# Gate-exponent products in both partition halves, and attention evictions moved from ScalarE to VectorE

## The diff under test

Four things. (1) The rows `asp` and `Asp` and the selection matrix are held twice, in partitions 0 to 63 and 64 to 127 (two DMA copies per layer fill the upper half of the rows), and the exponent products for bank 0 use the lower half and those for bank 1 the upper half, in turns. (2) The attention's transposed tiles inside the attention stage (kind `at`, 8 per layer) are evicted by VectorE, in the same unit or the next, instead of by ScalarE two units later. (3) The small Fourier groups `fp` get other places, and the assumed holding times of `slab` and `at` change. (4) Three row computations come one unit earlier, and the decay's exponentials are split over two units.

```diff
-HOLD = {..., "slab": 0.6, "at": 1.6, ...}
+HOLD = {..., "slab": 2.0, "at": 1.2, ...}
@@ _attention_sides
         if n < 3:
             early += [("vo", (9 + n,), 0), ("vo", (9 + n,), 1)]
-    early += [("fp", (0, c), None) for c in range(2)]
+            early.append(("fp", (n // 2, n % 2), None))
     for nt in range(NT):
         early += [("cv", (0, nt), 0), ("cv", (0, nt), 1)]
-        if nt < 2:
-            early.append(("fp", (1, nt), None))
+        if nt == 0:
+            early.append(("fp", (1, 1), None))
@@
-           22: "a1", ..., 28: "w0", 29: "w1", 30: "A1", ...}
+           22: "a1", ..., 27: "w0", 28: "w1", 30: "A1", ...}
-W_AT = 31
+W_AT = [30, 32]
@@ _attention_tasks
+            if it.kind == "at":
+                put(dve, u if UNITS[u][1] == 0 else u + 1, ("at", it))
+                continue
@@ sp_program
+            sp.wait_ge(self.g_as, l + 1)
+            for rows in (self.asp, self.Asp):
+                sp.dma_start(out=rows[64:128, :], in_=rows[0:64, :]).then_inc(self.d_as, 16)
@@ exponents
             for b in range(2):
                 pe.matmul(banks[b][:], lhsT=self.identb[:], rhs=self.maskb[:]...)
-                for d, t in enumerate(st["tiles"]):
-                    tok = slice(t * 128, (t + 1) * 128)
+            half = [slice(0, 64), slice(64, 128)]
+            for d, t in enumerate(st["tiles"]):
+                tok = slice(t * 128, (t + 1) * 128)
+                for b in range(2):
                     r = d * 4 + b
-                    pe.matmul(banks[b][:, d * 256:(d + 1) * 256], lhsT=self.asp[0:64, tok], rhs=one[:, r:r + 3:2, :], ...)
-                    for p in range(2):
-                        c0 = (2 * d + p) * 128
-                        mm = pe.matmul(banks[b][:, c0:c0 + 128], lhsT=neg[:, r + 2 * p, :], rhs=self.Asp[0:64, tok], ...)
+                    pe.matmul(banks[b][:, d * 256:(d + 1) * 256], lhsT=self.asp[half[b], tok], rhs=self.sel[half[b], 0, r:r + 3:2, :], ...)
+                for p in range(2):
+                    c0 = (2 * d + p) * 128
+                    for b in range(2):
+                        mm = pe.matmul(banks[b][:, c0:c0 + 128], lhsT=self.sel[half[b], 1, d * 4 + b + 2 * p, :],
+                                       rhs=self.Asp[half[b], tok], ...)
@@ dve_side
+        elif kind == "at":
+            tile = AITEMS[4 * it.args[0]]["q0"] // 128 + it.args[1]
+            dve.wait_ge(self.s_full[it.bank], it.n + 1)
+            dve.tensor_copy(out=self.attnT[:, :, tile * 128:(tile + 1) * 128],
+                            in_=bank[:].bitcast(BF16)...[:, 0:4, :]).then_inc(self.s_free[it.bank], 1)
```

More of the change, by code:

```diff
@@ L143 @@
 SLAB_SLOT = [1, 1, 1, 3, 4, 3, 4, 3, 4, 3]
-HOLD = {"ab": 1.6, "vo": 1.9, "fe": 1.6, "fo": 2.4, "fp": 1.3, "cv": 3.4, "gf": 1.6, "pf": 1.0, "slab": 0.6, "at": 1.6, "tr": 1.9,
+HOLD = {"ab": 1.6, "vo": 1.9, "fe": 1.6, "fo": 2.4, "fp": 1.3, "cv": 3.4, "gf": 1.6, "pf": 1.0, "slab": 2.0, "at": 1.2, "tr": 1.9,
         "kt": 2.0}
@@ L224 @@
 ROWS_AT = {8: "min", 9: "logf", 10: "sum0", 11: "sum1", 12: "sum2", 14: "a", 15: "max0", 16: "max1", 19: "max2", 21: "negm",
-           22: "a1", 23: "a2", 24: "a3", 25: "a4", 28: "w0", 29: "w1", 30: "A1", 32: "A2", 33: "A3", 34: "A4"}
+           22: "a1", 23: "a2", 24: "a3", 25: "a4", 27: "w0", 28: "w1", 30: "A1", 32: "A2", 33: "A3", 34: "A4"}
 TR_AT = 23
-W_AT = 31
+W_AT = [30, 32]
 P_SIDE, A_SIDE, A_TAIL, M_SIDE = [], [], [], []
@@ L387, in declare_io @@
         self.c_mask = self.din("c_mask", [128, 2, 128])
-        self.c_sel = self.din("c_sel", [64, 2, 8, 128])
+        self.c_sel = self.din("c_sel", [128, 2, 8, 128])
         self.c_bd = self.din("c_bd", [128, 256])
@@ L414, in memory @@
         self.maskb = persist("maskb", [128, 2, 128], BF16)
-        self.sel = persist("sel", [64, 2, 8, 128], BF16)
+        self.sel = persist("sel", [128, 2, 8, 128], BF16)
         self.bd = persist("bd", [128, 256], BF16)
@@ L479, in memory @@
         self.sigom = at("sigom", X + 18560, [128, 12, 256], BF16)
-        self.asp = at("asp", X + 24704, [64, T], BF16)
-        self.Asp = at("Asp", X + 27776, [64, T], BF16)
+        self.asp = at("asp", X + 24704, [128, T], BF16)
+        self.Asp = at("Asp", X + 27776, [128, T], BF16)
         self.t1 = at("t1", X + 30848, [64, T], F32)
@@ L572, in semaphores @@
         self.g_mf, self.g_w0, self.g_wi, self.g_as = sem("g_mf"), sem("g_w0"), sem("g_wi"), sem("g_as")
+        self.d_as = sem("d_as")
         self.k_e, self.k_wk, self.k_w, self.k_q = sem("k_e"), sem("k_wk"), sem("k_w"), sem("k_q")
@@ L657, in sp_program @@
                     self.d_om, 16)
-            sp.wait_ge(self.g_wi, l + 1)
+            sp.wait_ge(self.g_wi, 2 * (l + 1))
             for d in range(2):
                 sp.dma_start(out=self.wsc[d], in_=self.t1[32 * d:32 * d + 4, :]).then_inc(self.d_ws, 16)
+            sp.wait_ge(self.g_as, l + 1)
+            for rows in (self.asp, self.Asp):
+                sp.dma_start(out=rows[64:128, :], in_=rows[0:64, :]).then_inc(self.d_as, 16)
             for n in range(NPART):
@@ L1149, in pe_side @@
             c, p = it.args[0], 0 if it.kind == "fe" else 4
+            if c == 0 and half in (0, None):
+                self.pe_channels(pe, l, range(4 + p, 8 + p))
             if (it.kind, c) == ("fe", 0) and half in (0, None):
@@ L1160, in pe_side @@
                 pe.wait_ge(self.d_dft, 16)
+                self.pe_channels(pe, l, range(4))
             for n in range(4):
@@ L1166, in pe_side, with pe_channels @@
             mm.then_inc(self.s_full[it.bank], 1)
+    def pe_channels(self, pe, l, tiles):
+        for t in tiles:
+            ab = the(l, "ab", t)
+            pe.wait_ge(self.s_free[ab.bank], ab.n + 1)
     def pe_attention(self, pe, l):
@@ L1223, in pe_mcore @@
         pe.wait_ge(self.d_mask, 16)
-        one, neg = self.sel[0:64, 0, :, :], self.sel[0:64, 1, :, :]
         def exponents(i):
@@ L1236, in exponents @@
                           start=True, stop=False, skip_group_check=True)
-                for d, t in enumerate(st["tiles"]):
-                    tok = slice(t * 128, (t + 1) * 128)
+            half = [slice(0, 64), slice(64, 128)]
+            for d, t in enumerate(st["tiles"]):
+                tok = slice(t * 128, (t + 1) * 128)
+                for b in range(2):
                     r = d * 4 + b
-                    pe.matmul(banks[b][:, d * 256:(d + 1) * 256], lhsT=self.asp[0:64, tok], rhs=one[:, r:r + 3:2, :],
+                    pe.matmul(banks[b][:, d * 256:(d + 1) * 256], lhsT=self.asp[half[b], tok], rhs=self.sel[half[b], 0, r:r + 3:2, :],
                               start=False, stop=False, skip_group_check=True)
-                    for p in range(2):
-                        c0 = (2 * d + p) * 128
-                        mm = pe.matmul(banks[b][:, c0:c0 + 128], lhsT=neg[:, r + 2 * p, :], rhs=self.Asp[0:64, tok],
-                                       start=False, stop=(d == 1 and p == 1), skip_group_check=True)
+                for p in range(2):
+                    c0 = (2 * d + p) * 128
+                    for b in range(2):
+                        mm = pe.matmul(banks[b][:, c0:c0 + 128], lhsT=self.sel[half[b], 1, d * 4 + b + 2 * p, :],
+                                       rhs=self.Asp[half[b], tok], start=False, stop=(d == 1 and p == 1), skip_group_check=True)
             mm.then_inc(self.k_e, 1)
@@ L1308, in pe_mcore @@
         pe.wait_ge(self.a_ex, NU * (l + 1))
-        pe.wait_ge(self.g_as, l + 1)
+        pe.wait_ge(self.d_as, 32 * (l + 1))
         exponents(0)
@@ L1619, in act_attention @@
                 self.act_logf(act, l, u)
-            if u == W_AT:
-                self.act_decay(act, l)
+            if u in W_AT:
+                self.act_decay(act, l, W_AT.index(u))
             for what in A_TASKS[l][0].get(u, []):
@@ L1635, in act_logf, with act_decay @@
             act.activation(out=self.t1[:], in_=self.t1[:], func=AF.Ln, bias=self.pv[0:64, PV_ONE:PV_ONE + 1]).then_inc(self.g_ln, 1)
-    def act_decay(self, act, l):
+    def act_decay(self, act, l, d):
         act.wait_ge(self.g_w0, l + 1)
         v = self.t1[:].rearrange("p (t x) -> p t x", x=128)
[L1641 to L1644, removed]
+        r, tiles = ((0, slice(1, 4, 2)), (32, slice(0, 3, 2)))[d]
+        act.activation(out=v[r:r + 4, tiles, :], in_=v[r:r + 4, tiles, :], func=AF.Exp)
+        act.activation(out=v[r:r + 4, 4:12, :], in_=v[r:r + 4, 4:12, :], func=AF.Exp).then_inc(self.g_wi, 1)
     def act_side(self, act, l, kind, *args):
@@ L2030, in dve_side @@
                 self.s_free[it.bank], 1)
+        elif kind == "at":
+            tile = AITEMS[4 * it.args[0]]["q0"] // 128 + it.args[1]
+            dve.wait_ge(self.s_full[it.bank], it.n + 1)
+            dve.tensor_copy(out=self.attnT[:, :, tile * 128:(tile + 1) * 128],
+                            in_=bank[:].bitcast(BF16).rearrange("p (i c) -> p i c", c=128)[:, 0:4, :]).then_inc(
+                self.s_free[it.bank], 1)
```

(20 more changed lines are left out.)

## What the kernel has to compute

```python
def _attend(q, k, v):                       # blocks of 128 queries
    s = jnp.einsum('bqhgd,bkhd->bhgqk', qi, k) * scale
    return jnp.einsum('bhgqk,bkhd->bqhgd', softmax(s), v)

def _fourier(u):                            # over (positions, 64 channels)
    return jnp.fft.fft2(ug, axes=(1, 3), norm='ortho').real

# mLSTM, one chunk, 4 heads, forward and backward
dmat = b[..., :, None] - b[..., None, :] + ig[..., None, :]
dmat = jnp.where(tril, dmat, -jnp.inf)
w = jnp.exp(dmat - mj[..., None])           # the exponents
s = jnp.einsum('blhd,bshd->bhls', qc, kc) * w

merged = g_a * (attn @ w_pa) + g_m * (hm @ w_pm) + g_f * (fo @ w_pf)
```

## Baseline

| what | value |
|---|---|
| median of three runs | 1816.66 us |
| lowest run | 1813.95 us |
| the profiled execution's own time | 1814.87 us |
| its span, slowest core | 1813.3 us |
| mean granted TensorE clock of that core | 0.972 |
| TensorE busy in the span | 1659.1 us (91%) |
| VectorE / ScalarE busy | 692.1 us (38%) / 732.7 us (40%) |
| TensorE / VectorE / ScalarE busy in 200 to 372 us (attention stage, layer 0) | 151.82 / 68.89 / 106.48 of 172 us |
| the same in 372 to 560 us (mostly the mLSTM stage and the merge) | 177.54 / 91.46 / 62.89 of 188 us |
| chain that ended last | TensorE 79%, VectorE 6%, issue 5%, ScalarE 4% |

### Profiler output for the unedited kernel

The page is one execution under the profiler, slowest core; times in us unless marked ns, Lnnn a source line. Parts: engine busy times, 40 slices in busy tenths (PEclk is TensorE's granted clock), DMA queues, the critical chain, the costliest instruction groups (busy, mean ns, idle before and its releaser), DMA issues.

```text
span 1813.3 us, 29627 instructions; the slowest of 8 cores (1806.6 to 1813.3 us)
## 1 busy us (share of the span) xinstructions
PE 1659.1 (91%) x10584; PEld 781.1 (43%) x10584; DVE 692.1 (38%) x1121; ACT 732.7 (40%) x1176; POOL 414.6 (23%) x443
## 2 busy tenths in 40 slices
PE   5687888989999999999998788898989999999999
PEld 4333434444444444444443343334444444444454
DVE  2573742345535221221228465334553532111111
ACT  4557756633426311111325687664342631111111
POOL 1381100036560011111016500003656102000100
PEclk8798999999999999999999899999999999999999
DMA  9936594892566189779171324158146529451812
GB/s 229 148 126 93 78 138 82 147 232 40 65 168 75 18 117 127 101 97 88 47 136 42 55 43 60 47 115 219 40 55 184 62 32 102 52 58 17 97 49 58
DMA packets 196957, 169.59 MB, mean 94 GB/s; under 512 B 57984, under 2 KB 184320, under 8 KB 194256
## 3 DMA queue, kind: packets, MB, share of 16 engines
q0 software_dynamic: 153072, 95.59, 42.3%
q1 hardware_dynamic: 43744, 72.11, 12.6%
HBM read 229.08 MB, written 34.19 MB: 145 GB/s over the span
## 4 chain that ended last, share of the span: by engine, by line
PE 79%; DVE 6%; issue 5%; ACT 4%; POOL 3%; DMA 2%; another core or an unknown queue 0%; SPq 0%; DVEq 0%; ACTq 0%; POOLq 0%
PE bank L1422 25%; PE bank L1450 13%; PE bank L1104 9%; PE bank L1395 4%; PE bank L1364 4%; PE bank L1119 3%; PE bank L1181 3%; PE bank L1195 3%; PE bank L1135 3%; PE bank L1127 3%; PE bank L1356 1%; PE bank L982 1%; DMA xtmp<-xin 1%; PE bank L988 1%; PE bank L1155 1%
## 5 line engine op out<-in xcount | busy, mean ns | idle before, releaser
L1422 PE MATMUL bank<-hT,wb 128*128 128x512 bf16 x2112 | 462.3, 381 | 6.6 <-DVE hid L2287 6.6
L1422 PEld LDWEIGHTS bank<-hT,wb 128*128 128x128 bf16 x2112 | 206.7, 98 | 257.5 <-issue 14.0
L1450 PE MATMUL bank<-hid,f2w 128*128 128x512 bf16 x1056 | 235.4, 379 | 1.0 <-DVE modT L1887 1.0
L2287 DVE TENSOR_TENSOR hid<-bank,fsl 128x512 bf16<-128x512 f32 x132 | 91.1, 691 | 365.9 <-ACT fsl L1827 365.9
L1827 ACT ACTIVATE fsl<-bank 128x512 bf16<-128x512 f32 x132 | 78.6, 597 | 373.0 <-PE bank L1422 372.2
L1608 ACT ACTIVATE PT<-bank 128x1024 bf16<-128x1024 f32 x176 | 180.1, 1024 | 84.0 <-PE bank L1181 83.2
L1104 PE MATMUL bank<-hT,wb 128*128 128x512 bf16 x768 | 191.0, 386 | 20.8 <-DVE gab L2029 6.1
L1450 PEld LDWEIGHTS bank<-hid,f2w 128*128 128x128 bf16 x1056 | 103.3, 98 | 120.4 <-issue 1.0
L1503 ACT ACTIVATE nsq<-xT 128x512 bf16<-128x512 f32 x96 | 59.2, 627 | 142.7 <-DVE xT L2298 90.8
L1104 PEld LDWEIGHTS bank<-hT,wb 128*128 128x128 bf16 x768 | 69.9, 99 | 102.4 <-issue 31.5
L2298 DVE SCALAR_TENSOR_TENSOR xT<-bank,modT,xT 128x512 f32<-128x512 f32 x48 | 36.0, 751 | 196.5 <-PE bank L1450 196.5
(11 more groups left out here) (208 smaller groups left out, 2118.8 us busy)
## 6 DMA issues: line engine op xcount, KB each, us to landing
wb<-w_f POOLq DMA_DIRECT2D x44, 512.0 KB, 10.5
wb<-w_in POOLq DMA_DIRECT2D x20, 1024.0 KB, 14.0
wb<-w_ada POOLq DMA_DIRECT2D x20, 1024.0 KB, 16.4
xs<-xT SPq DMA_DIRECT2D x6, 2048.0 KB, 6.8
fsc<-gfb SPq DMA_DIRECT2D x48, 256.0 KB, 3.6
part<-fsc SPq DMA_DIRECT2D x8, 1536.0 KB, 12.3
xT<-xs SPq DMA_DIRECT2D x6, 2048.0 KB, 16.6
f2w<-w_f POOLq DMA_DIRECT2D x16, 704.0 KB, 18.4
```

What stands on the lines that cost most here:

```text
L1422: mm = pe.matmul(banks[(2 * i + gv) % 6][:], lhsT=wv[:, k, c0:c0 + 128], rhs=self.hT[:, nt, k, :], start=(k == 0), stop=(k == 7))
L1450: mm = pe.matmul(banks[FBANK[g % 5]][:], lhsT=self.f2w[j][:, k, :], rhs=self.hid[:, k, nt * 512:(nt + 1) * 512], start=(k == 0), stop=(k = ...
L2287: dve.tensor_tensor(out=self.hid[:, j, nt * 512:(nt + 1) * 512], in0=self.banks[(2 * i + 1) % 6][:], in1=self.fsl[i % 2][:], op=ALU.mult). ...
```

## Forecast, written ahead of the run

The prediction took TensorE, 91% busy, to bound both stages: 1815 less 14 (exponents) less 11 (attention stage) is 1790, set at 1792 us for small losses, range 1780 to 1807.

## Measured

Change in run time: +0.32%.

The kernel with the change took 1822.87 us (median of 8 runs, lowest 1819.46); the kernel before, on the same chip, 1815.81 us. The ratio is 1.0032, 95% interval 1.0021 to 1.0043: slower by 6 to 7 us, where 24 us less were forecast. One run of each kernel, at 2048 and 2036 us, is not in the ratio: the cores of one die showed a lower granted clock in it.

What follows compares the result with a forecast made beforehand.

Steps and rivals of the forecast that it cites:

- the exponents of a step get 0.6 us shorter: mLSTM stage: bank 1's exponent products run under bank 0's, so a step's exponents take about 1.1 us, not 1.73.
- most of these 14 us stay: mLSTM stage: 0.6 us in 24 steps, 14 us, mostly stays; a little goes to waits on gates and w_pa load.
- copying on VectorE shortens the waits on attnT, as VectorE has room: Attention stage: VectorE's copying attacks the 3.3 us wait on attnT from ScalarE's copy, made two units late.
- the way to a slower kernel: VectorE's copies wait for transposes, holding up work behind; TensorE stalls 1.6 us at 16 copies, exponents' gain lost: about 1840 us.
- the waits on foT and modT go, some form elsewhere, and 11 of 19 us remain: Attention stage: spread groups, longer hold and VectorE copies attack 19 us of waits; some form elsewhere, so 11 us counted.

## Looking back

### Why the prediction was wrong

The kernel got slower by 0.3% (1815.8 to 1822.9 us), where 1792 us were forecast. The main cause is VectorE's copies of the transposed attention tiles (attnT): with only them given back to ScalarE the changed kernel took 1812.6 us (ratio to before 0.9971), and added, beside the exponents, to the kernel before, they took it to 1829.3 us (ratio 1.0074). They cost 10 to 13 us. The forecast was 14 us less from the exponents and 11 less from the attention stage. The exponents gave nothing, and what the other places, holding times and row timing saved, about 5 us (0.9971 with all of them and ScalarE's copies, 1.0000 without them), was too little to cover the copies.

- **The step that the exponents of a step get 0.6 us shorter.** Right: 1.14 us instead of 1.73, because the products of the two banks now run in opposite partition halves: after the masks, twelve products in two halves take about 0.6 us, as six in one half did. The Trainium skill, "TensorE: Matmul & The Clock Gate", Part 3: Packing small matmuls, says that small products placed in different tiles of the array run concurrently. The trace agrees.

- **The step that most of these 14 us stay.** It failed. With the exponents alone changed, the kernel took 1817.5 us against 1817.4 of before. The prediction had ruled out ScalarE's exponential as what TensorE waits for, and gave the waits on gates and on the w_pa load "a little"; they took all of it. A gate group (eight products with the gate weights) reuses the bank of a product that VectorE must first read, and VectorE made four normalisation operations before it; the long exponents had been the cover. TensorE's waits there (on gab) rose from 6.1 to 16.4 us, and the wait for w_pa from 3.6 to 8.0. With VectorE's gate product put ahead of the normalisation the same exponents gave their gain (1803.0 us, mLSTM stage 112 instead of 120 us per layer, waits on gab 1.9 us, though that for w_pa stayed at 7.8), while that order alone on the kernel before gave at most 0.2%.

- **The step that copying on VectorE shortens the waits on attnT, as VectorE has room.** It failed. A copy took 0.42 us on VectorE and 0.59 on ScalarE, and VectorE was 38% busy, but it takes its list in order. At the four longest waits it had been idle for 3.5 to 4.8 us; then the transposes and other work became ready together, and convolution taps (1.6 us), in two cases a normalisation too, stood ahead of the copy. Two further copies, with waits of 1.28 and 1.67 us, stood behind pairs of scans of 2.3 us each. TensorE's waits for attnT went from 10.0 us (the prediction had counted 3.3 of them) to 16.7. The prediction named VectorE's order as the way to a slower kernel, but as copies that hold up the work behind them, 1.6 us at each of 16. The trace shows copies held up by work ahead of them, four of them for 2.3 to 3.3 us.

- **The clock was left out.** After those four waits the next eight products of 512 columns took 3.25, 3.54, 3.25 and 2.31 us instead of 1.89, at a granted clock of 0.57 and 0.51 in the two stretches of layer 0, so mostly at the lower level of 1.2 GHz; after a wait of 1.53 us in the kernel before they took 1.89 at a clock of 1.00. That is 4.8 us more on these four groups. Over all eight cores of that execution 31 of the 32 groups behind such waits were slow. The Trainium skill, "TensorE: Matmul & The Clock Gate", Why this matters for your kernels, warns that idle gaps between bursts of products bring the clock down to half. The trace agrees for these 31, and not for the last: after a wait of 3.31 us in core 0 its eight products took 1.89 us.

- **The step that the waits on foT and modT go, some form elsewhere, and 11 of 19 us remain.** Right in kind: those waits fell from 15.7 us to 1.6. The size was wrong: with ScalarE's copies kept, the other edits gave about 5 us. In their place, against the kernel with the exponents alone (each in its slowest core), TensorE waited 6.1 us more for the gate weights, 2.8 us more for thv, which ScalarE writes, and 2.9 us more for parts of the convolution. The wait for the gate weights comes from the places of the small Fourier groups: put between the large ones, they let the large ones end later, and the load that takes their weight slot was issued 22 us after the previous load of w_in (layer 0, all cores), instead of 18 us before the change and with these places put back. With them put back no core had that wait, waits on foT came back (7.0 us), and the kernel took 1821.2 us, no measurable difference. So the 5 us seem to lie in the holding times and the row timing. That adds up effects of different runs, and how much is the longer assumed holding time of the slabs and how much the two earlier row computations was not tried apart.

### What to carry to other kernels

A long product group is also cover: before shortening it, ask which eviction ran under it and what stands ahead of that eviction in its engine's list; the shortening and the reordering may pay only together. When work moves to an engine with more idle time, look at what is queued directly ahead of it at each place, not at the busy share. And price a stall of TensorE of two to three microseconds with the slow products that can follow it.

### What the runs showed of the hardware

- Products with 64 contraction rows in opposite partition halves, into different banks, overlap fully at both widths: a pair of 256 columns with two pairs of 128 took 0.23 us (421.48 to 421.71 us), and one product of 256 with two of 128 in one half had taken 0.24 us before (421.32 to 421.56 us).
- Single waits within an otherwise busy stage can cost the clock: after waits of 2.71 and 3.30 us the granted clock of the next 3.2 to 3.4 us was 0.57 and 0.51; after one of 1.53 us in the kernel before it was 1.00. The length alone does not decide: in the kernel before, the same wait of 2.69 us left 0.50 in layer 0 and 1.00 in layer 1, and with the exponents alone changed one wait of 1.73 us was followed by eight products in 3.46 us.
- One load of the same kind, the gate weights of 1 MB, cost different cores different waits in the same execution. In layer 0 it landed 9.3 to 9.8 us after its issue in three cores, which waited 0 to 0.4 us, and 11.0 to 13.6 us after it in the other five, which waited 1.7 to 4.3 us. The copies' longest wait was equal in all cores (3.3 us). The slowest core rose more (1813.3 to 1821.6 us) than the mean of the cores (1810.4 to 1815.5); that this load is the reason is not shown.
